# Moving the column permutation of the expert rows from the norm's writes to TensorE's transposes, and transposing the hidden rows as fp32r

## What was changed

The normed rows are written in their own column order by all three engines, and the transposes of the gathered rows pick every eighth column themselves. The router's transposes of `h` read it through a second tensor, `h_r`, of type fp32r at the same address, with the fp32r identity and output, in place of float32.

```diff
         h = at("h", [P, NT, D], F, A)
+        h_r = at("h_r", [P, NT, D], FR, A)
...
-                row = hn[1][:, :].rearrange("p (k q) -> p k q", k=KD)
-                pool.tensor_tensor(row, row, gain[:, :].rearrange("p (q k) -> p k q", k=KD), ALU.mult
-                                   ).then_inc(hn_ready, 1)
+                pool.tensor_tensor(hn[1][:, :], hn[1][:, :], gain[:, :], ALU.mult).then_inc(hn_ready, 1)
...
-                act.activation(hn[1][:, :].rearrange("p (k q) -> p q k", k=KD),
-                               h[:, 3, :].rearrange("p (q k) -> p q k", k=KD), ACT.Copy, scale=rstd[:, 3:4]
-                               ).then_inc(row_scaled, 1)
+                act.activation(hn[1][:, :], h[:, 3, :], ACT.Copy, scale=rstd[:, 3:4]).then_inc(row_scaled, 1)
...
-                o, i0, i1 = hn[r % 2][:, :], h[:, r, :], gain[:, :]
-                if first in (4, 12):
-                    o = o.rearrange("p (k q) -> p q k", k=KD)
-                    i0, i1 = (t.rearrange("p (q k) -> p q k", k=KD) for t in (i0, i1))
-                dve.scalar_tensor_tensor(out=o, in0=i0, scalar=rstd[:, r:r + 1], in1=i1, op0=ALU.mult, op1=ALU.mult
-                                         ).then_inc(hn_ready, 1)
+                dve.scalar_tensor_tensor(out=hn[r % 2][:, :], in0=h[:, r, :], scalar=rstd[:, r:r + 1],
+                                         in1=gain[:, :], op0=ALU.mult, op1=ALU.mult).then_inc(hn_ready, 1)
...
                 for k in range(KD):
-                    ins = pe.transpose(ps[:, 2 * r + k // 4, (k % 4) * P:(k % 4 + 1) * P], h[:, r, k::KD],
-                                       ident[:, :])
+                    ins = pe.transpose(ps_r[:, 2 * r + k // 4, (k % 4) * P:(k % 4 + 1) * P], h_r[:, r, k::KD],
+                                       ident_r[:, :])
...
                         ins = pe.transpose(ps_r[:, 2 + k // 4, (k % 4) * P:(k % 4 + 1) * P],
-                                           x_rows_r[:, k * P:(k + 1) * P], ident_r[:, :])
+                                           x_rows_r[:, k::KD], ident_r[:, :])
```

## The computation

```python
def hierarchical_moe(x, w_coarse, b_coarse, w_fine, b_fine, w_gate, w_up, w_down):
    t = x.reshape(-1, D)
    coarse_prob = jax.nn.softmax((t @ w_coarse) + b_coarse, axis=-1)
    p_top, g_top = lax.top_k(coarse_prob, 1)                 # one group of 4
    fine_logits = ...                                        # 4 experts of that group
    f_val, f_idx = lax.top_k(fine_logits, 2)
    gate = p_top * jax.nn.softmax(f_val, axis=-1)
    for e in range(N_EXPERTS):                               # 16 experts, D_FF 512
        h = jax.nn.silu(t @ w_gate[e]) * (t @ w_up[e])
        out = out + combine[:, e:e + 1] * (h @ w_down[e])

for i in range(DEPTH):
    hn = rms_norm(h, norm_mix[i]);  h = h + mixer_i(hn)
    hn = rms_norm(h, norm_ffn[i]);  h = h + hierarchical_moe(hn, ...)
return rms_norm(h, norm_final)
```

## Where the time went without the edit

| what | value |
|---|---|
| time, median of 3 runs | 1496.41 us (1495.82 to 1497.12) |
| the profiled execution: time, span | 1495.82 us, 1493.7 us |
| TensorE busy | 1347.6 us (90%) |
| VectorE busy | 966.9 us (65%) |
| ScalarE busy | 755.3 us (51%) |
| GpSimd busy | 207.5 us (14%) |
| chain that ended last | TensorE 85%, VectorE 6%, ScalarE 2%, DMA 2%, issue 2% |
| mean granted TensorE clock | 0.959 of full |

### Profiler output for the unedited kernel

How to read it: one execution, slowest core, us unless ns; L and a number is a source line. 1 busy time by engine, 2 the same in 40 slices (tenths; PEclk the granted TensorE clock), 3 DMA queues, 4 the chain that set the end, 5 groups by cost and what they waited for, 6 DMA issues and landing times.

```text
span 1493.7 us, 20627 instructions
## 1 busy us (share of the span) xinstructions
PE 1347.6 (90%) x7255; PEld 1115.1 (75%) x7255; DVE 966.9 (65%) x1157; ACT 755.3 (51%) x839; POOL 207.5 (14%) x308
## 2 busy tenths in 40 slices
PE   5999976999999929999998999999888699999991
PEld 4888765888888728888877888887766588888870
DVE  5445366999998763342458434254846699999984
ACT  4222244788888632422256242225614388788871
POOL 4000021111111111120200111020002111111112
PEclk9999987999999959999999999999999799999996
DMA  6232336999999752232210223221033699999964
GB/s 214 85 125 79 148 125 222 364 387 389 393 392 388 302 213 85 80 111 85 93 49 2 90 80 113 85 85 57 2 142 121 224 364 389 392 392 387 388 261 181
DMA packets 83885, 301.96 MB, mean 202 GB/s; under 512 B 12379, under 2 KB 12403, under 8 KB 67444
## 3 DMA queue, kind: packets, MB, share of 16 engines
q1 hardware_dynamic: 74324, 283.87, 51.2%
q0 software_dynamic: 9504, 17.33, 3.0%
HBM read 293.28 MB, written 25.17 MB: 213 GB/s over the span
## 4 chain that ended last, share of the span: by engine, by line
PE 85%; DVE 6%; ACT 2%; DMA 2%; issue 2%; SPq 1%; POOL 0%; POOLq 0%; DVEq 0%; ACTq 0%
PE ps L302 26%; PE ps L304 25%; PE ps L303 25%; PE ps L1590 2%; PE ps L1439 2%; DVE probT L1236 1%; PE ps L1640 1%; PE ps L1544 1%; PE ps L1576 1%; DMA x_rows<-hn_rows,tok_list 1%; ACT prob L772 1%; DVE hn L908 1%; DMA y_pick<-y_rows 1%; PE ps L1446 1%; PE ps L1561 1%
## 5 line engine op out<-in xcount | busy, mean ns | idle before, releaser
L302 PE MATMUL ps<-W_hi,xT_hi_all 128*128 128x512 f32 x1408 | 560.4, 398 | 18.9 <-DVE xT_lo_all L1054 9.8
L304 PE MATMUL ps<-W_hi,xT_lo_all 128*128 128x512 f32 x1408 | 552.5, 392 | 0.0
L303 PE MATMUL ps<-W_lo,xT_hi_all 128*128 128x512 f32 x1408 | 551.3, 392 | 0.0
L1046 DVE TENSOR_TENSOR W_lo<-m_raw,W_hi 128x2048 fp32r<-128x2048 f32 x192 | 435.4, 2291 | 64.4 <-ACT W_hi L666 64.4
L666 ACT ACTIVATE W_hi<-m_raw 128x2048 fp32r<-128x2048 f32 x192 | 366.9, 1914 | 46.4 <-PE ps L304 45.4
L302 PEld LDWEIGHTS ps<-W_hi,xT_hi_all 128*128 128x128 f32 x1408 | 266.1, 189 | 76.7 <-issue 7.3
L863 DVE TENSOR_TENSOR W_lo<-raw,W_hi 128x2048 fp32r<-128x2048 f32 x56 | 135.2, 2415 | 287.9 <-ACT W_hi L618 287.8
L304 PEld LDWEIGHTS ps<-W_hi,xT_lo_all 128*128 128x128 f32 x1408 | 266.2, 189 | 57.8
L303 PEld LDWEIGHTS ps<-W_lo,xT_hi_all 128*128 128x128 f32 x1408 | 266.7, 189 | 52.3
L618 ACT ACTIVATE W_hi<-raw 128x2048 fp32r<-128x2048 f32 x56 | 107.0, 1913 | 366.7 <-PE ps L304 365.3
L587 POOL TENSOR_TENSOR qk_rot<-rope_a,rope_b 128x512 f32<-128x512 f32 x48 | 61.8, 1292 | 394.1 <-DVE rope_b L1298 393.9
(11 more groups left out here) (210 smaller groups left out, 1332.7 us busy)
## 6 DMA issues: line engine op xcount, KB each, us to landing
m_raw<-in_w_gate_dram SPq DMA_DIRECT2D x64, 1024.0 KB, 8.3
m_raw<-in_w_up_dram SPq DMA_DIRECT2D x64, 1024.0 KB, 9.5
m_raw<-in_w_down_dram SPq DMA_DIRECT2D x64, 1024.0 KB, 9.6
raw<-in_attn_w_qkv_dram SPq DMA_DIRECT2D x36, 1024.0 KB, 5.0
raw<-in_conv_w_in_dram SPq DMA_DIRECT2D x12, 1024.0 KB, 5.1
y_pick<-y_rows SPq DMA_DIRECT2D x16, 512.0 KB, 7.1
raw<-in_conv_w_out_dram SPq DMA_DIRECT2D x4, 1024.0 KB, 5.0
hn_rows<-hn SPq DMA_DIRECT2D x8, 512.0 KB, 2.6
```

The lines of the kernel that those rows point to most:

```text
L302: pe.matmul(o, a_hi, b_hi, start=first, stop=False)
L303: pe.matmul(o, a_hi, b_lo, start=False, stop=False)
L304: return pe.matmul(o, a_lo, b_hi, start=False, stop=last)
L1046: dve.tensor_tensor(MW_lo[c % MSPLIT][:, :, :], m_raw[c % MRAW][:, :, :], MW_hi[c % MSPLIT][:, :, :].bitcast(F), ALU.subtract).then_inc(s[ ...
```

## Forecast, written ahead of the run

TensorE was taken to bound the expert loops, and VectorE, TensorE and GpSimd the path from last projection to first gather. Strided read +8, plain writes -4, `h` transposes -1 made +3 us: 1499.2 us, within 1492 to 1503.

## On the chip

New time over old: 1.0061, so slower.

The changed kernel took 1507.05 us (median of 5 runs, 1504.88 to 1509.18) against 1497.12 us, a ratio of 1.0061 with a 95% interval of 1.0051 to 1.0073: 9.9 us slower. The traced execution took 1504.83 us, with a span of 1502.8 us (before 1495.82 and 1493.7). Both traced executions lie at the fast end of their kernel's times, so what follows from the two traces accounts for their 9.1 us and not for every execution.

What follows compares the result with a forecast made beforehand.

Steps and rivals of the forecast that it cites:

- TensorE bounds the expert loops, so the transposes' cost is paid in full: In the expert loops: TensorE is busy without a gap, so anything its transposes cost is paid in full.
- A strided fp32r transpose costs 25 to 32 ns more than a contiguous one, 7 to 9 us in all: Expert loops: each of 272 transposes of gathered rows, reading every eighth element, costs 25 to 32 ns more, 7 to 9 us.
- The type change of the `h` transposes gives up to 2 us, likely little: Router: 64 float32 transposes of `h` becoming fp32r give at most 2 us, likely little; -1 us in the sum.
- Plain writes give 2 us in each layer before the first gather: Last projection to first gather: contiguous writes shorten VectorE's and ScalarE's rows and "beats", 2 us a layer, 4 us together.
- Nothing further on reacts to an earlier start: Behind the first gather: no term for any reaction to an earlier start; the sum had only read, writes and `h` transposes.

## Afterwards

### Why the prediction was wrong

The forecast was 1499.2 us, some 3 us slower than before, within 1492 to 1503 us; measured were 1507.05 us, 9.9 us slower. The direction was right. Two things failed most: the read was priced too low, and the clock behind TensorE's waits had no term. (3 us on the 1496.41 us of the kernel before is 1499.4 us and not 1499.2, a slip of no weight.)

The main cause of the 9.9 us is the strided read of the gathered rows. Put alone into the kernel before, it made it 12.2 us slower (1510.29 against 1498.11 us). Eight transposes took 0.97 us in place of 0.63 and each of the items' periods 17.83 us in place of 17.50. Of the 34 groups of eight 32 ran at full clock, and 32 times 0.33 us is 10.6 us, paid in full because TensorE is busy without a gap in the loop. In the trace of that kernel the clock also fell behind a wait at the second item of both layers, 1.5 us each. With unused matmuls issued in TensorE's waits, so that the clock did not fall behind them, the kernel with the strided read and the fp32r transposes of `h` took 1503.45 us and the one with neither 1491.86: 11.6 us for the two together.

- **TensorE bounds the expert loops, so the transposes' cost is paid in full.** Right: the period grew by 0.32 to 0.34 us, eight transposes by 0.34 us.
- **A strided fp32r transpose costs 25 to 32 ns more than a contiguous one, 7 to 9 us in all.** This step failed in size: it costs 43 ns (122 ns against 79, a group of eight divided by eight), 10.4 us in the traced pair. The bound came from float32 transposes of `h`, 112 ns each, on the thought that part of it was their type. It was the other way round: with the same stride in the same place, sixteen of them took 1.79 us in float32 and 2.04 us in fp32r. The size of the step does not explain it either: steps of 2 and 4 elements cost 1.02 and 1.04 us for eight. All three steps tried took the price. In the traces the load of the rows into TensorE took 188 ns where it took 139 with contiguous columns; why it is slower is open.
- **The type change of the `h` transposes gives up to 2 us, likely little.** Wrong in sign: it cost 0.25 us in sixteen and 0.08 us in eight, and the matmul behind each group took 0.30 us in place of 0.24. That is 0.45 us in each layer (0.25 + 0.08 + 2 x 0.06), about 0.9 us; at the first transposes of gathered rows 0.3 us of it was left in each layer (30.28 us after the turned `h` rows, against 29.96 with float32 transposes and the same plain writes).
- **Plain writes give 2 us in each layer before the first gather.** The mechanism and the size were right. VectorE's row fell from 2.08 to 1.28 us, ScalarE's from 2.09 to 1.15, and "beats", the first comparison of the routing, from 1.73 to 0.54 us, as GpSimd's product (the norm of the fourth row) ended at 212.31 us and not at 214.28. From the turned `h` rows to the first transposes of gathered rows the changed kernel needed 30.28 us where it had needed 32.02 (layer 1: 29.92 and 31.85), with the slower `h` transposes inside. With the plain writes alone it needed 29.96 and 29.62 us, 2.1 and 2.2 us less. In both layers of all eight traces of the two kernels and their variants "beats" ended 0.35 us after the GpSimd product, so its end was set by that product's, in the changed kernel too. "SBUF — State Buffer" of the Trainium skill (Terms) describes a port pair that VectorE and GpSimd lock for a whole instruction; the traces agree.
- **Nothing further on reacts to an earlier start.** The sum had no term for it and gave no reason, and it failed. TensorE waits 2.45 us for VectorE's low part at the second item and 2.3 us ahead of the last product of each loop. In the traced execution before, the clock stayed at 2.4 GHz after each; in the changed kernel it fell to 1.2 GHz after the last one in both layers, 1.6 us each, 3.2 us together, and the first items lost another 0.8 and 0.4 us, mostly to more matmuls at the low level (in layer 0 the clock came up 9.6 us after the first transposes of gathered rows, where it had been 8.0). With only the plain writes it fell at both waits in both layers, about 1.55 and 1.6 us each, and the kernel was a mere 1.2 us faster than before. Filling the waits with nine unused matmuls, in time that TensorE spent idle, took the changed kernel from 1507.05 to 1503.45 us and the one with only the plain writes from 1496.87 to 1491.86 us, with no fall left at either place in their traces. The kernel before took 1497.12, 1498.11 and 1497.88 us beside the changed kernel, the one with only the plain writes and the filled ones, so the drift between these measurements is under 1 us. "TensorE: Matmul & The Clock Gate" of the Trainium skill, Part 1, says that the clock gate's window is free-running and does not start anew with the kernel; by that, where a wait falls decides whether it costs anything. The runs fit it, in that waits of the same length were followed by both levels, but none shows the window itself.

In numbers: forecast +8 for the read, -1 for the `h` transposes and -4 for the writes, +3 us. In the traced pair the read took 10.4 us (9.7 in thirty periods, 0.7 in the last stretches), the clock some 4.3 us (3.2 in the last stretches, about 1.1 in the first items), and the stretches to the gathers gave 5.3 us. Of these 3.7 us are the plain writes less the slower `h` transposes, and 1.6 us arose ahead of the changed code, mostly because the clock came up sooner in the attention stage. The stretches behind the loops gave 0.6 us; the sum is about 9 us. The type of the `h` transposes was not run alone; its cost is read from the traces of kernels with and without it.

### What to carry to other kernels

If a permutation can sit either in a write made a few times by engines with slack or in a read that the bounding engine makes in a loop, price one trip through the loop and multiply: here 2 us a layer stood against 0.33 us in each of some 17 reads of an item's rows a layer. Price it from the same type with the same step, since a neighbour of another type misled here in sign. And where TensorE waits about 2 us among dense matmuls, expect that a shift upstream can turn the clock's fall behind the wait on or off; compare the granted clock behind each such wait before a gain is counted or missed.

### What the runs showed of the hardware

- Transposes of 128x128 at full clock, a group divided by its number: fp32r contiguous 79 ns, fp32r with a step of 8 elements 122 ns (128 in the groups of sixteen), with steps of 2 and 4 128 and 130 ns; float32 with a step of 8, 112 ns. At half clock the step hardly shows: eight in 1.32 to 1.34 us against 1.27 contiguous, which is why rows at half clock were no price for a stretch at full clock.
- A wait of 2.27 to 2.45 us of TensorE in the expert loops was followed by the lower clock in some kernels and not in others, 14 times in 24 (six traces, two waits in each layer); a fall cost 1.5 to 1.6 us. Nine fp32r matmuls of 512 columns in the wait (2.32 us) kept the clock at 1.00, 8 times in 8.
- On VectorE a 128x1024 product of two tensors and a scalar took 2.08 us with its output written in permuted order (neighbours 128 elements apart, both inputs read in order) and 1.28 us plain. ScalarE's scaled copy of the same size, permuted in the same way, took 2.09 and 1.15 us. GpSimd's product took 2.85 us with only the gain read at a step of 8 and 2.38 us plain.
- A 128x320 VectorE operation with both inputs in SBUF ended 0.35 us after the GpSimd product beside it in all 16 cases (eight traces, two layers), whether it had started 0.2 or 1.4 to 1.6 us before that product's end. GpSimd's 128x1 `msq` beside VectorE's norm of a row took 1.78 us with the permuted row and 1.1 us with the plain one, ending with that row both times (within 0.1 us), and 0.19 us where no such row ran.
